# Memory heads of a hybrid encoder step: numerators and prompt state from high and low parts

## The chip, the cores and the metric

One NeuronCore of one Trainium2 chip runs the whole step. The metric is device microseconds for one execution of the program, the median of several runs.

## The reference

One layer of a streaming encoder. The new stream has 16 meta tokens and 256 frames (272 rows), eight running streams have 16 frames each (128 rows). The layer is `x + mix @ w_out`, then a squared-ReLU MLP; `mix` joins a differential attention and four mLSTM heads ("memory heads"). The change touches the memory heads alone:

```python
A = jnp.exp(D - mt[..., None]) * jnp.einsum('bthd,bshd->bhts', qb, kb)
num = (jnp.einsum('bhts,bshe->bthe', A, vb)
       + jnp.moveaxis(iw, 1, 2)[..., None] * jnp.einsum('bhed,bthd->bthe', C, qb))
den = jnp.maximum(jnp.abs(jnp.sum(A, axis=-1) + iw * jnp.einsum('bhd,bthd->bht', n, qb)), jnp.exp(-mt))
h = num / jnp.moveaxis(den, 1, 2)[..., None]
C_new = dec[..., None, None] * C + jnp.einsum('bhs,bshe,bshd->bhed', sw, vb, kb)
```

Head size is 128 for queries and keys, 256 for values. All data are fp32.

## The kernel before

All 400 rows (272 of the prompt, 128 of the streams) go through each weight once. A weight tile is split into a high part (ScalarE, `split_hi`, to fp32r) and a low part (VectorE, `split_lo`, the rest), and a product with activations, which are split as well, is three fp32r products: high by high, high by low, low by high (`mm_tile`, `mm_out`). `w_hi` and `w_lo` hold one tile of four quarters, so ScalarE is at most four quarters ahead of TensorE. A quarter (12 products in the input projection) is a *slot*.

The work of the memory heads is laid between these slots. `HEAD_AT` gives each step of a head a slot, `head_plan` moves it by 13 slots for each head, starting two slots into tile 42; every engine does its own part of a step when its loop comes to that slot, in the order of the list. ScalarE and VectorE do their slot's split first. The order on an engine is thus fixed; semaphores do the rest.

For one head: `rows` (VectorE turns keys and values, loaded as 32x32 blocks into `kv_blk`, to rows `kv_rows` = `k_rows`, `v_rows`; makes the weighted keys `k_swp`), `decay`, `scores` (TensorE), `expo` (ScalarE, exponentials in `expo`), `weigh` (VectorE multiplies `expo` by the scores and frees the banks of `sx`, `sy`), `cn` (TensorE, new states of the streams, `new_state`, which needs the bank of `sx`), `num` (TensorE, `numerators`), `hsum`/`hroot` (normalising), `cp` (TensorE, prompt state, `new_rest`), `og...` (output gate from `mo`), `hturn`, `gate`. `v_rows` has two columns of ones behind the 256 values, so a product also gives the sum: 258 columns (`DVX`). The products of `num` and `cp` are in fp32.

GpSimd (POOL) issues the loads of the heads, in order: blocks of head 0, then `load_C(0)`, `load_mo(0)`, `load_v_blocks(1)`, `load_mo(1)`, then for each head the stores of its states and the loads for later heads. `kv_blk` has two buffers. `load_mo(h)` fetches the rows of the output gate of head h. They are output tiles 40+2h and 41+2h of the input projection; VectorE writes such a tile to `stage`, and SyncE stores it to `mo_d` (semaphores `spilled0`, `spilled1`). SyncE's queue also holds the weight loads and the loads of state blocks (`C_blk`). `load_mo` begins with

```python
for i in range(2):
    e.wait_ge(S(f"spilled{i}"), 16 * (4 + h + 1))
```

Of the kernel before, what the change touches and what calls it, by code (L numbers as in the profile page):

```python
# [20 lines left out]
P = 128  # L21
# [7 lines left out]
NPR = META + SEQ  # L29
# [79 lines left out]
def w_parts(step):  # L109


    if is_pair(step):
# [164 lines left out]
def build(nc, x_prompt, x_sample, cache_k, cache_v, state_C, state_n, state_m, meta_tokens, rel_bias, norm1_g,  # L277
# [6 lines left out]
    with ctx:  # L284
# [110 lines left out]
        with ExitStack() as s:  # L395
            kv_blk = sb("kv_blk", [P, 2, 4, 12, 32], scope=s)
            cB = sb("cB", [P, NH, TOK], scope=s)
            gmask = sb("gmask", [P, 2, P], scope=s)
            bmask = sb("bmask", [P, BD], scope=s)
            n_blk = sb("n_blk", [P, BD * NH], scope=s)  # L400

            mo = sb("mo", [P, 2, 2, TOK], scope=s)
            og_abs = sb("og_abs", [P, 2, TOK], scope=s)
            kv_rows = sb("kv_rows", [P, 4, P + DVX], scope=s)
            k_rows, v_rows = kv_rows[:, :, 0:P], kv_rows[:, :, P:P + DVX]
            iwB = sb("iwB", [P, NH, NS], scope=s)
            h_rows = sb("h_rows", [P, 3, DV], scope=s)
# [6 lines left out]
            k_swp = sb("k_swp", [P, 3, P], scope=s)  # L414
            C_pout = sb("C_pout", [P, DV // 32, 32], scope=s)
# [305 lines left out]
        def _(e):  # L721
# [11 lines left out]
            dma(xn[0:TAIL, 3, later], x_prompt[0, 2 * P - META:SEQ, later], "x_small")  # L733
            e.memset(gw[:].bitcast(F32), 0.0).then_inc(S("gw_padded"), 1)
            e.tensor_copy(ones_r[:], ones[:]).then_inc(S("consts"), 1)
# [102 lines left out]
            def load_v_blocks(h):  # L838

                e.wait_ge(S("keys_out"), 16 * (h + 1))  # L840
                for i in range(2):
                    e.wait_ge(S(f"spilled{i}"), 16 * (h + 1))
                at, there = 3 * h * P * TOK, f"v_blk_in{h % 2}"
                for j in range(4):
                    rows = slice(32 * j, 32 * j + 32)
                    dma(kv_blk[rows, h % 2, 0], bass.AP(tensor=kv_d.tensor, offset=at + NPR + 32 * j,
                                                        ap=[[TOK, 32], [32 * TOK, 12], [1, 32]]), there)
                    for r in (1, 2):
                        dma(kv_blk[rows, h % 2, r], bass.AP(tensor=kv_d.tensor, offset=at + P * (r - 1) + 32 * j,
                                                            ap=[[TOK, 32], [32 * TOK, 12], [1, 32]]), there)  # L850
                dma(kv_blk[0:32, h % 2, 3, :, 0:TAIL], bass.AP(tensor=kv_d.tensor, offset=at + 2 * P,
                                                               ap=[[TOK, 32], [32 * TOK, 12], [1, TAIL]]), there)

            e.wait_ge(S("blocks_turned"), 4 * BD)
            e.memset(kv_blk[0:32, 0, 3, :, TAIL:32], 0.0).then_inc(S("v_blk_padded"), 1)
            load_v_blocks(0)
# [25 lines left out]

            e.memset(kv_blk[0:32, 1, 3, :, TAIL:32], 0.0).then_inc(S("v_blk_padded"), 1)
# [191 lines left out]
        def _(e):  # L1075
# [29 lines left out]
            def rows_and_gates(r):  # L1105
                square_rows(r)
                if r == 1:
                    e.wait_ge(S("gw_in"), 16)
                    e.wait_ge(S("gw_padded"), 1)
                    e.activation(gw_hi, gw_raw[:], ACT.Copy).then_inc(S("gw_hi_made"), 1)  # L1110
# [289 lines left out]
        def _(e):  # L1400
# [155 lines left out]
            for h in range(NH):  # L1556
                for t in range(2):
# [4 lines left out]
            e.tensor_copy(n_t[:, 0:PAST].rearrange("p (x r) -> p x r", r=32),  # L1562
                          bias_s[:, 0:PAST].rearrange("p (r x) -> p x r", x=8)).then_inc(S("bias_ordered"), 1)
            e.wait_ge(S("bias_ordered"), 1)
            e.tensor_copy(bias_s[:, 0:PAST], n_t[:, 0:PAST]).then_inc(S("bias_masked"), 1)
# [107 lines left out]
            def att_work():  # L1673

                for slot, what, n in ATT_PLAN:
# [11 lines left out]
                    elif what == "mask":  # L1687
                        e.memset(w_new[:], 0.0).then_inc(S("w_new_zero"), 1)
                        e.memset(q_pad[:, :, 1], 0.0).then_inc(S("w_new_zero"), 1)
                        e.wait_ge(S("w_new_zero"), 2)  # L1690
                        e.wait_ge(S("bias_masked"), 2)
                        e.wait_ge(S("lam_prod"), 3)
# [187 lines left out]
            def enter():  # L1880
                e.wait_ge(S("ml_in"), 16 * 15)
                done(e, ("o", STEPS[-1]))
                e.transpose(nT[:].rearrange("p b h -> p (b h)"), n_blk[:]).then_inc(S("seq_paired"), 1)
                e.memset(kv_rows[:, 3], 0.0).then_inc(S("pads_zero"), 1)
# [17 lines left out]
            def head_work():  # L1902
                for slot, what, h in HEAD_PLAN:
# [9 lines left out]
                    elif what == "rows":  # L1913
                        if h:
                            done(e, ("cp", h - 1))
                        e.wait_ge(S(f"v_blk_in{h % 2}"), 16 * 13 * (h // 2 + 1))
                        e.wait_ge(S("v_blk_padded"), h % 2 + 1)
                        e.transpose(kv_rows[0:32, 3, 0:P + DV], kv_blk[0:32, h % 2, 3].rearrange("p i t -> p (i t)"))
                        e.transpose(kv_rows[:, 0:3, 0:P + DV],
                                    kv_blk[:, h % 2, 0:3].rearrange("p r i t -> p r (i t)")).then_inc(S("v_turned"), 1)  # L1920
# [3 lines left out]
                        ts(k_swp[0:TAIL, 2], k_rows[0:TAIL, 3], cols[0:TAIL, 1, 3, h:h + 1], None, ALU.mult)  # L1924
                    elif what == "decay":
# [146 lines left out]
        def _(e):  # L2072
# [41 lines left out]
            for k in range(KT):  # L2114
# [3 lines left out]
                if k == KT // 2 - 1:  # L2118
                    e.wait_ge(S("consts"), 4)
                    e.wait_ge(S("diag_made"), 2)  # L2120
# [12 lines left out]
            def qk_sums(t, q):  # L2133
# [4 lines left out]
                elif q == 1:  # L2138
                    if u == 0:
                        e.wait_ge(S("consts"), 4)  # L2140
                    e.wait_ge(S("n_low"), u + 1)
# [105 lines left out]


            def numerators(h):
                read_out(e, ("sx", h), ("sy", h))  # L2250
                e.wait_ge(S("v_turned"), h + 1)
                e.wait_ge(S("states_turned"), 4 * h + 4)
                e.wait_ge(S("q_iw_made"), h + 1)
                s_cols, late, tail = expo[:, 0:P], EXPO_LATE, EXPO_TAIL
                b = fill(e, ("num", 0, h))
                mm(b[:, 0:DVX], s_cols, v_rows[:, 0], True, False)
                for x in range(2):
# [7 lines left out]
                mm(b[:, 0:DVX], expo[:, 2 * P:3 * P], v_rows[:, 1], True, False)  # L2265
                mm(b[:, 0:DVX], expo[:, late + P:late + 2 * P], v_rows[:, 2], False, False)
                filled(mm(b[:, 0:DVX], expo[:, tail:tail + P], v_rows[:, 3], False, True), ("num", 2, h))

# [154 lines left out]
```

## Time and profile before

| | us |
|---|---|
| median of 3 runs | 1729.21 (1729.02 to 1730.05) |
| the profiled execution | 1731.61 |
| its span, first to last instruction | 1729.8 |
| TensorE busy in it | 1721.6 (100%) |
| VectorE, ScalarE, GpSimd busy | 905.6, 654.4, 405.3 |

The profile is of one execution. Its span leaves out what lies before the first and behind the last instruction. Busy time of TensorE (PE) is that of its records, which overlap; steps between starts say more than durations. POOL is GpSimd, DVE VectorE, ACT ScalarE, SP SyncE; a name behind "<-" in brackets is what ended an idle time.

### The profile page before, as it was taken

What the parts mean: (1) busy time and instruction counts of PE and PEld (TensorE: products, weight loads), DVE (VectorE), ACT (ScalarE), POOL (GpSimd) and SP (SyncE); (2) the same over time, 40 slices, a digit from 0 to 9 for tenths busy, and PEclk for the clock granted to TensorE, in tenths of its full rate; (3) what the DMA queues carried; (4) which work ended last, traced back from release to release, by engine and by line L of the source; (5) the groups of instructions that cost most, each with busy time, mean ns of one, the idle gap of its engine ahead of it and who ended that gap; (6) DMA issues with size and microseconds to landing.
All of it is one profiled execution on the core that took longest, in us unless ns stands there. A gap on an engine that the chain in (4) does not pass through costs nothing.

```text
span 1729.8 us, 24600 instructions
## 1 busy us (share of the span) xinstructions
PE 1721.6 (100%) x8414; PEld 1465.8 (85%) x8414; DVE 905.6 (52%) x1669; ACT 654.4 (38%) x1224; POOL 405.3 (23%) x596
## 2 busy tenths in 40 slices
PE   9999999999999999999999999999999999999999
PEld 8999999999987878888888888887888888888887
DVE  5634776655687666545433554343465334456333
ACT  5324754444444444333332333232333332333332
POOL 2721010002451253433000343000343100234100
PEclk9999999999999999999999999999999999999999
DMA  8775479999898586665344565444556444555542
GB/s 193 201 171 150 129 175 219 220 205 218 238 257 260 154 215 204 176 185 162 123 131 123 164 184 175 128 127 124 159 166 183 140 132 121 163 166 170 173 144 97
DMA packets 295939, 295.18 MB, mean 171 GB/s; under 512 B 97184, under 2 KB 202716, under 8 KB 295836
## 3 DMA queue, kind: packets, MB, share of 16 engines
q1 hardware_dynamic: 255606, 222.91, 47.0%
q0 software_dynamic: 25168, 67.06, 14.9%
q10 hardware_dynamic: 15062, 3.86, 1.1%
q8 instruction: 62, 1.02, 0.2%
q14 instruction: 41, 0.34, 0.1%
HBM read 261.51 MB, written 38.02 MB: 173 GB/s over the span
## 4 chain that ended last, share of the span: by engine, by line
PE 96%; DVE 2%; issue 1%; DMA 1%; POOL 0%; ACT 0%; ACTq 0%; DVEq 0%; POOLq 0%
PE bank L674 9%; PE bank L633 9%; PE bank L675 9%; PE bank L634 9%; PE bank L632 9%; PE bank L673 9%; PE acc L534 8%; PE acc L535 7%; PE acc L536 7%; PE bank L2074 3%; PE ssb L632 2%; PE ssb L633 2%; PE ssb L634 2%; PE ssb L673 2%; PE ssb L674 2%; PE ssb L675 2%
## 5 line engine op out<-in xcount | busy, mean ns | idle before, releaser
L514 DVE TENSOR_TENSOR w_lo<-raw,w_hi 128x512 fp32r<-128x512 f32 x768 | 537.7, 706 | 754.5 <-ACT w_hi L505 753.7
L505 ACT ACTIVATE w_hi<-raw 128x512 fp32r<-128x512 f32 x768 | 482.7, 631 | 956.1 <-PE acc L536 189.6
L534 PE MATMUL acc<-a_hi,w_hi 128*128 128x400 f32 (+1 forms) x768 | 267.4, 348 | 0.2 <-DVE w_lo L514 0.2
L535 PE MATMUL acc<-a_lo,w_hi 128*128 128x400 f32 (+1 forms) x768 | 262.9, 342 | 0.0
L536 PE MATMUL acc<-a_hi,w_lo 128*128 128x400 f32 (+1 forms) x768 | 262.4, 342 | 0.0
L632 PE MATMUL bank<-w_hi,x2g_hi 128*128 128x512 f32 x640 | 252.0, 394 | 1.4 <-issue 1.4
L613 POOL DMA_DIRECT2D u_turned<-m x192 | 123.8, 652 | 552.9 <-DVE m L2017 552.1
L674 PE MATMUL bank<-w_lo,a_hi 128*128 128x512 f32 x640 | 253.0, 395 | 0.0
L633 PE MATMUL bank<-w_lo,x2g_hi 128*128 128x512 f32 x640 | 252.8, 395 | 0.0
L675 PE MATMUL bank<-w_hi,a_lo 128*128 128x512 f32 x640 | 252.6, 395 | 0.0
L634 PE MATMUL bank<-w_hi,x2g_lo 128*128 128x512 f32 x640 | 252.2, 394 | 0.0
L673 PE MATMUL bank<-w_hi,a_hi 128*128 128x512 f32 x640 | 252.1, 394 | 0.0
L534 PEld LDWEIGHTS acc<-a_hi,w_hi 128*128 128x128 f32 x768 | 144.2, 188 | 4.0 <-issue 2.4
L632 PEld LDWEIGHTS bank<-w_hi,x2g_hi 128*128 128x128 f32 x640 | 120.4, 188 | 29.5 <-issue 1.8
L536 PEld LDWEIGHTS acc<-a_hi,w_lo 128*128 128x128 f32 x768 | 144.8, 189 | 0.0
L535 PEld LDWEIGHTS acc<-a_lo,w_hi 128*128 128x128 f32 x768 | 144.3, 188 | 0.3
L675 PEld LDWEIGHTS bank<-w_hi,a_lo 128*128 128x128 f32 x640 | 120.7, 189 | 27.7
L674 PEld LDWEIGHTS bank<-w_lo,a_hi 128*128 128x128 f32 x640 | 120.3, 188 | 28.0
L673 PEld LDWEIGHTS bank<-w_hi,a_hi 128*128 128x128 f32 x640 | 120.4, 188 | 27.8
L634 PEld LDWEIGHTS bank<-w_hi,x2g_lo 128*128 128x128 f32 x640 | 120.6, 188 | 27.6
L633 PEld LDWEIGHTS bank<-w_lo,x2g_hi 128*128 128x128 f32 x640 | 120.3, 188 | 27.6
L943 POOL TENSOR_TENSOR a_lo<-stage,a_hi 128x384 fp32r<-128x384 f32 x64 | 71.7, 1150 | 121.4 <-ACT a_hi L1359 121.4
(351 smaller groups left out, 1819.4 us busy)
## 6 DMA issues: line engine op xcount, KB each, us to landing
raw<-in_w_up SPq DMA_DIRECT2D x128, 512.0 KB, 3.8
raw<-in_w_down SPq DMA_DIRECT2D x128, 512.0 KB, 3.8
raw<-in_w_in SPq DMA_DIRECT2D x94, 512.0 KB, 4.7
raw<-in_w_out SPq DMA_DIRECT2D x32, 512.0 KB, 6.0
u_turned<-m POOLq DMA_DIRECT2D x192, 64.0 KB, 2.9
stage<-u_turned POOLq DMA_DIRECT2D x16, 768.0 KB, 6.0
vc<-in_cache_v POOLq DMA_DIRECT2D x32, 256.0 KB, 7.0
kc<-in_cache_k SPq DMA_DIRECT2D x128, 64.0 KB, 3.7
```

Source lines behind the costliest of these rows:

```text
L505: e.activation(w_hi[:, q], raw[:, slot, 4 * (q % 2):4 * (q % 2) + 4, :], ACT.Copy).then_inc(hi_ready, 1)
L514: e.tensor_tensor(w_lo[:, q], raw[:, slot, 4 * (q % 2):4 * (q % 2) + 4, :], w_hi[:, q].bitcast(F32), ALU.subtract).then_inc(lo_ready, 1)
L534: e.matmul(out, w_hi[:, q, kk], hi[:, k, at], start=k == 0, stop=False, skip_group_check=True)
L535: e.matmul(out, w_hi[:, q, kk], lo[:, k, at], start=False, stop=False, skip_group_check=True)
L536: last = e.matmul(out, w_lo[:, q, kk], hi[:, k, at], start=False, stop=k == KT - 1, skip_group_check=True)
L613: e.dma_start(bass.AP(tensor=u_turned_d.tensor, offset=(b % 2) * 4 * P * 3 * P + Y_STARTS[r] - META + 32 * a, ap=[[3 * P, 32], [32 * 3 * P ...
L632: e.matmul(to, x2g_hi[:, k, rows], hi_w, start=k == 0, stop=False, skip_group_check=True)
L633: e.matmul(to, x2g_hi[:, k, rows], lo_w, start=False, stop=False, skip_group_check=True)
L634: last = e.matmul(to, x2g_lo[:, k, rows], hi_w, start=False, stop=k == KT - 1, skip_group_check=True)
L673: e.matmul(out, a_hi[:, k, rows], hi_w, start=k == 0, stop=False, skip_group_check=True)
L674: e.matmul(out, a_hi[:, k, rows], lo_w, start=False, stop=False, skip_group_check=True)
L675: last = e.matmul(out, a_lo[:, k, rows], hi_w, start=False, stop=k == KT - 1, skip_group_check=True)
```

## The change

The five prompt products of `numerators` and the three of `new_rest` no longer run in fp32: each becomes three fp32r products of high and low parts (`in_parts`). The product with the streams' rows and those with the states (`C_T`, `swm`) stay in fp32. The parts are made per head: `kv_hi` (ScalarE, `v_hi` and `k_swp_hi`), `expo_hi` (ScalarE), `expo_lo` (VectorE), and `v_lo`, `k_swp_lo` (GpSimd, at the head of its per-head loop). `numerators` waits for `kv_lo` and `expo_low` at its start. `kv_blk` has one buffer: the blocks of head h+1 are loaded by GpSimd behind the low parts of head h. A few semaphores are joined to make room.

```diff
-HEAD_AT = (("rows", 0), ("decay", 0), ("scores", 1), ("expo", 1), ("ksw", 1), ("weigh", 3), ("cn", 4),
+HEAD_AT = (("rows", 0), ("decay", 0), ("scores", 1), ("expo", 1), ("ksw", 1), ("kv_hi", 2), ("weigh", 3),
+           ("expo_hi", 4), ("expo_lo", 4), ("cn", 4),
...
-            kv_blk = sb("kv_blk", [P, 2, 4, 12, 32], scope=s)
+            kv_blk = sb("kv_blk", [P, 4, 12, 32], scope=s)
...
             load_C(0)
             load_mo(0)
-            load_v_blocks(1)
             load_mo(1)
             for h in range(NH):
 
+                if h:
+                    done(e, ("cp", h - 1))
+                e.wait_ge(S("head_hi"), 2 * h + 1)
+                e.tensor_tensor(v_lo[:], v_rows[:, 1:4], v_hi[:].bitcast(F32), ALU.subtract).then_inc(S("kv_lo"), 1)
+                e.tensor_tensor(k_swp_lo[:], k_swp[:], k_swp_hi[:].bitcast(F32), ALU.subtract).then_inc(S("kv_lo"), 1)
+                if h + 1 < NH:
+                    e.wait_ge(S("v_turned"), h + 1)
+                    load_v_blocks(h + 1)
                 read_out(e, ("cn", h, 3))
...
                 if h + 2 < NH:
 
-                    e.wait_ge(S("v_turned"), h + 1)
-                    load_v_blocks(h + 2)
                     read_out(e, ("hT", 0, h), ("hT", 1, h))
                     load_mo(h + 2)
...
+                    elif what == "kv_hi":
+                        e.wait_ge(S("k_swp_made"), h + 1)
+                        e.activation(v_hi[:], v_rows[:, 1:4], ACT.Copy)
+                        e.activation(k_swp_hi[:], k_swp[:], ACT.Copy).then_inc(S("head_hi"), 1)
+                    elif what == "expo_hi":
+                        read_out(e, ("sx", h), ("sy", h))
+                        if h:
+                            e.wait_ge(S("og_log"), h)
+                        e.activation(expo_hi[:], expo[:, P:], ACT.Copy).then_inc(S("head_hi"), 1)
...
+                    elif what == "expo_lo":
+                        read_out(e, ("sx", h), ("sy", h))
+                        e.wait_ge(S("head_hi"), 2 * h + 2)
+                        if h:
+                            done(e, ("hT", 1, h - 1))
+                        tt(expo_lo[:], expo[:, P:], expo_hi[:].bitcast(F32), ALU.subtract).then_inc(S("expo_low"), 1)
...
+            def in_parts(out, held, rows, first, last):
+
+                (held_hi, held_lo), (rows_hi, rows_lo) = held, rows
+                mm(out, held_hi, rows_hi, first, False)
+                mm(out, held_hi, rows_lo, False, False)
+                return mm(out, held_lo, rows_hi, False, last)
+
             def numerators(h):
-                read_out(e, ("sx", h), ("sy", h))
-                e.wait_ge(S("v_turned"), h + 1)
+                e.wait_ge(S("kv_lo"), 2 * h + 1)
+                e.wait_ge(S("expo_low"), h + 1)
                 e.wait_ge(S("states_turned"), 4 * h + 4)
...
-                mm(b[:, 0:DVX], expo[:, P:2 * P], v_rows[:, 1], True, False)
-                filled(mm(b[:, 0:DVX], expo[:, late:late + P], v_rows[:, 2], False, True), ("num", 1, h))
+                in_parts(b[:, 0:DVX], weights(P), values(1), True, False)
+                filled(in_parts(b[:, 0:DVX], weights(late), values(2), False, True), ("num", 1, h))
...
             def new_rest(h):
                 b = fill(e, ("cp", h))
+                e.wait_ge(S("kv_lo"), 2 * h + 2)
                 for r in range(1, 4):
-                    mm(b[:, 0:DVX], k_swp[:, r - 1], v_rows[:, r], r == 1, r == 3)
+                    in_parts(b[:, 0:DVX], (k_swp_hi[:, r - 1], k_swp_lo[:, r - 1]), (v_hi[:, r - 1], v_lo[:, r - 1]), r == 1, r == 3)
```

On GpSimd, where it enters the heads, these stood before (`L723` is the helper that issues a DMA; the waits are named by semaphore):

```order
L723 DMA mo<-mo_d 128x2x400 [waits spilled1,spilled0]
L723 DMA kv_blk<-kv_d 32x12x32 [waits spilled1,spilled0,keys_out]
L723 DMA kv_blk<-kv_d 32x12x32 x11
L723 DMA kv_blk<-kv_d 32x12x16
L723 DMA mo<-mo_d 128x2x400 [waits spilled1,spilled0]
L723 DMA out<-C_rows 128x8x128 [waits bank_free3]
```

and these stand there now:

```order
L732 DMA mo<-mo_d 128x2x400 [waits spilled1,spilled0] x2
L900 TENSOR_TENSOR v_lo<-kv_rows,v_hi 128x774 [waits head_hi]
L901 TENSOR_TENSOR k_swp_lo<-k_swp,k_swp_hi 128x384
L732 DMA kv_blk<-kv_d 32x12x32 [waits spilled0,spilled1,keys_out,v_turned]
L732 DMA kv_blk<-kv_d 32x12x32 x11
L732 DMA kv_blk<-kv_d 32x12x16
L732 DMA out<-C_rows 128x8x128 [waits bank_free3]
```

The loads of the gate rows of heads 0 and 1 now follow each other, the two subtractions of head 0 come behind both, and the blocks of head 1 behind these.

On TensorE, at the numerators of head 0, this stood before (the bank named first in a row is where the sums go):

```order
L2074 MATMUL bank<-kv_rows,expo 128x258 [waits states_turned,q_iw_made,v_turned,bank_free4,bank_free3]
L2074 MATMUL bank<-C_T,q_iw 32x258 x8
L2074 MATMUL bank<-kv_rows,expo 128x258 [waits bank_free0]
L2074 MATMUL bank<-kv_rows,expo 128x258
L2074 MATMUL bank<-kv_rows,expo 128x258 [waits bank_free1]
```

and this is the beginning of what stands there now:

```order
L2105 MATMUL bank<-kv_rows,expo 128x258 [waits q_iw_made,states_turned,bank_free4,expo_low,kv_lo]
L2105 MATMUL bank<-C_T,q_iw 32x258 x8
L2105 MATMUL bank<-v_hi,expo_hi 128x258 [waits bank_free0]
L2105 MATMUL bank<-v_lo,expo_hi 128x258
L2105 MATMUL bank<-v_hi,expo_lo 128x258
```

The first row of the step, which is still an fp32 product, now carries the waits for `kv_lo` and `expo_low`.

On ScalarE, between the exponentials of head 0 and the sums of its numerators, the splits of the weights now have the copies between them:

```order
L1282 ACTIVATE expo<-expo,row_cols 16x16
L514 ACTIVATE w_hi<-raw 128x512 [waits w_used,raw_landed0]
L1287 ACTIVATE v_hi<-kv_rows 128x774 [waits k_swp_made]
L1288 ACTIVATE k_swp_hi<-k_swp 128x384
L514 ACTIVATE w_hi<-raw 128x512 [waits w_used,raw_landed0]
L514 ACTIVATE w_hi<-raw 128x512 [waits w_used,raw_landed1]
L1293 ACTIVATE expo_hi<-expo 128x640 [waits bank_free4,bank_free3]
L514 ACTIVATE w_hi<-raw 128x512 [waits w_used,raw_landed1]
```

Before, the five splits of this stretch followed each other with nothing between them.

## Rows read from the trace of the kernel before

**Rows 1.** The page: busy time by engine, and the chain that ended last.
```profile
PE 1721.6 (100%) x8414; PEld 1465.8 (85%) x8414; DVE 905.6 (52%) x1669; ACT 654.4 (38%) x1224; POOL 405.3 (23%) x596
...
PE 96%; DVE 2%; issue 1%; DMA 1%; POOL 0%; ACT 0%; ACTq 0%; DVEq 0%; POOLq 0%
```

**Rows 2.** Stretch of head 0: window, length, busy us and instructions of each engine.
```profile
453.00:475.00 22.00, 21.54 (x139) 19.56 (x138) 12.85 (x42) 9.18 (x21) 8.10 (x13) 1.00 0.95 246
```

**Rows 3.** TensorE in order of time, heads 0 and 1: start, length, instruction.
```profile
453.72 1.15 PE L2074 MATMUL bank<-k_sw,kv_rows 32*128 32x256 f32 x16 [0.47 <-DVE expo L1810]
...
459.09 0.60 PE L2074 MATMUL bank<-kv_rows,expo 128*128 128x258 f32 x2
...
460.63 2.44 PE L2074 MATMUL bank<-kv_rows,expo 128*128 128x258 f32 x10
...
465.00 1.47 PE L2074 MATMUL bank<-kv_rows,k_swp 128*128 128x258 f32 x6
466.31 0.28 PE L2074 MATMUL bank<-swm,kv_rows 128*128 128x8 f32 x2
...
494.97 0.60 PE L2074 MATMUL bank<-kv_rows,expo 128*128 128x258 f32 x2
```

**Rows 4.** TensorE in order of time, first and last of twelve products at the end.
```profile
1725.17 0.28 PE L689 MATMUL ssb<-w_hi,a_hi 128*128 128x256 f32 x1
...
1726.45 0.28 PE L691 MATMUL acc<-w_hi,a_lo 128*128 128x256 f32 x1
```

**Rows 5.** GpSimd in order of time, loads of the heads.
```profile
448.29 7.96 POOL L723 DMA_DIRECT2D kv_blk<-kv_d  x13
467.61 0.72 POOL L723 DMA_DIRECT2D mo<-mo_d  x1 [11.36 <-DMA mo_d<-stage]
...
493.42 0.72 POOL L723 DMA_DIRECT2D mo<-mo_d  x1 [7.05 <-DMA mo_d<-stage]
```

**Rows 6.** SyncE in order of time; then DMA issues of 440 to 500: count, size, us to landing.
```profile
459.06 0.59 SPq L1023 DMA_DIRECT2D C_blk<-state_blocks  x1
459.69 1.21 SPq L991 DMA_DIRECT2D mo_d<-stage  x1
...
481.90 0.41 SPq L991 DMA_DIRECT2D mo_d<-stage  x1
...
kv_blk<-kv_d POOLq DMA_DIRECT2D x24, 48.0 KB, 6.0
...
mo_d<-stage SPq DMA_DIRECT2D x5, 200.0 KB, 7.3
```

**Rows 7.** GpSimd's subtractions in the MLP: shortest, median and longest in ns.
```profile
L943 POOL TENSOR_TENSOR a_lo<-stage,a_hi x64: 1007/1065/1487, 710.7 to 1616.7; 128x384 fp32r<-128x384 f32 x64
```

**Rows 8.** ScalarE in order of time.
```profile
451.15 1.14 ACT L505 ACTIVATE w_hi<-raw 128x512 fp32r<-128x512 f32 x2
...
473.50 0.88 ACT L1292 ACTIVATE og_abs<-og_abs 128x800 f32<-128x800 f32 x1
474.26 0.63 ACT L505 ACTIVATE w_hi<-raw 128x512 fp32r<-128x512 f32 x1
...
487.62 0.63 ACT L505 ACTIVATE w_hi<-raw 128x512 fp32r<-128x512 f32 x1 [0.48 <-PE acc L536]
...
495.77 1.75 ACT L1317 ACTIVATE a_hi<-zt 128x384 fp32r<-128x384 f32 x4
```

**Rows 9.** VectorE in order of time.
```profile
453.43 0.15 DVE L1810 TENSOR_TENSOR expo<-expo,bank 16x16 f32<-16x16 f32 x1
...
457.92 0.69 DVE L514 TENSOR_TENSOR w_lo<-raw,w_hi 128x512 fp32r<-128x512 f32 x1 [2.19 <-ACT w_hi L505]
...
481.79 0.56 DVE L1918 STREAM_TRANSPOSE kv_rows<-kv_blk 32x384 f32<-32x384 f32 x1
```

**Rows 10.** TensorE in order of time, the kernel's first 13 us.
```profile
1.69 6.47 PE L2099 MATMUL acc<-ones 128*128 128x512 f32 x8 [1.69 <-POOL ident L728]
8.09 0.23 PE L2081 MATMUL bank<-ident,g_rows 16*128 16x16 f32 x1
...
10.05 1.88 PE L2099 MATMUL acc<-ones 128*128 128x512 f32 x4
11.77 1.91 PE L2094 MATMUL bank<-ident,xn 128*128 128x128 f32 x16
```

More of the change, by code:

```diff
@@ L402, in build @@
             mo = sb("mo", [P, 2, 2, TOK], scope=s)
+            with ExitStack() as s_n:
+                expo_hi = sb("expo_hi", [P, 5 * P], F32R, scope=s_n)
             og_abs = sb("og_abs", [P, 2, TOK], scope=s)
@@ L406, in build @@
             iwB = sb("iwB", [P, NH, NS], scope=s)
+            with ExitStack() as s_n:
+                expo_lo = sb("expo_lo", [P, 5 * P], F32R, scope=s_n)
             h_rows = sb("h_rows", [P, 3, DV], scope=s)
@@ L414, in build @@
             k_swp = sb("k_swp", [P, 3, P], scope=s)
+            k_swp_hi = sb("k_swp_hi", [P, 3, P], F32R, scope=s)
+            k_swp_lo = sb("k_swp_lo", [P, 3, P], F32R, scope=s)
+            v_hi = sb("v_hi", [P, 3, DVX], F32R, scope=s)
+            v_lo = sb("v_lo", [P, 3, DVX], F32R, scope=s)
             C_pout = sb("C_pout", [P, DV // 32, 32], scope=s)
@@ L842, in load_v_blocks @@
                     e.wait_ge(S(f"spilled{i}"), 16 * (h + 1))
[L843 removed]
+                at, there = 3 * h * P * TOK, "v_blk_in"
                 for j in range(4):
                     rows = slice(32 * j, 32 * j + 32)
[L846 removed]
+                    dma(kv_blk[rows, 0], bass.AP(tensor=kv_d.tensor, offset=at + NPR + 32 * j,
                                                         ap=[[TOK, 32], [32 * TOK, 12], [1, 32]]), there)
                     for r in (1, 2):
[L849 removed]
+                        dma(kv_blk[rows, r], bass.AP(tensor=kv_d.tensor, offset=at + P * (r - 1) + 32 * j,
                                                             ap=[[TOK, 32], [32 * TOK, 12], [1, 32]]), there)
[L851 removed]
+                dma(kv_blk[0:32, 3, :, 0:TAIL], bass.AP(tensor=kv_d.tensor, offset=at + 2 * P,
                                                                ap=[[TOK, 32], [32 * TOK, 12], [1, TAIL]]), there)
             e.wait_ge(S("blocks_turned"), 4 * BD)
[L855 removed]
+            e.memset(kv_blk[0:32, 3, :, TAIL:32], 0.0).then_inc(S("v_blk_padded"), 1)
             load_v_blocks(0)
@@ L1915, in head_work @@
                             done(e, ("cp", h - 1))
-                        e.wait_ge(S(f"v_blk_in{h % 2}"), 16 * 13 * (h // 2 + 1))
-                        e.wait_ge(S("v_blk_padded"), h % 2 + 1)
-                        e.transpose(kv_rows[0:32, 3, 0:P + DV], kv_blk[0:32, h % 2, 3].rearrange("p i t -> p (i t)"))
+                            e.wait_ge(S("kv_lo"), 2 * h)
+                        e.wait_ge(S("v_blk_in"), 16 * 13 * (h + 1))
+                        e.wait_ge(S("v_blk_padded"), 1)
+                        e.transpose(kv_rows[0:32, 3, 0:P + DV], kv_blk[0:32, 3].rearrange("p i t -> p (i t)"))
                         e.transpose(kv_rows[:, 0:3, 0:P + DV],
-                                    kv_blk[:, h % 2, 0:3].rearrange("p r i t -> p r (i t)")).then_inc(S("v_turned"), 1)
+                                    kv_blk[:, 0:3].rearrange("p r i t -> p r (i t)")).then_inc(S("v_turned"), 1)
                         e.wait_ge(S("v_turned"), h + 1)
@@ L2246, in _ @@
             side.finish()
+            def in_parts(out, held, rows, first, last):
[3 more added lines that the diff above has]
+                return mm(out, held_lo, rows_hi, False, last)
             def numerators(h):
-                read_out(e, ("sx", h), ("sy", h))
-                e.wait_ge(S("v_turned"), h + 1)
+                e.wait_ge(S("kv_lo"), 2 * h + 1)
+                e.wait_ge(S("expo_low"), h + 1)
                 e.wait_ge(S("states_turned"), 4 * h + 4)
                 e.wait_ge(S("q_iw_made"), h + 1)
-                s_cols, late, tail = expo[:, 0:P], EXPO_LATE, EXPO_TAIL
+                weights = lambda at: (expo_hi[:, at - P:at], expo_lo[:, at - P:at])
+                values = lambda r: (v_hi[:, r - 1], v_lo[:, r - 1])
+                late, tail = EXPO_LATE, EXPO_TAIL
                 b = fill(e, ("num", 0, h))
-                mm(b[:, 0:DVX], s_cols, v_rows[:, 0], True, False)
+                mm(b[:, 0:DVX], expo[:, 0:P], v_rows[:, 0], True, False)
                 for x in range(2):
@@ L2261, in numerators @@
                 b = fill(e, ("num", 1, h))
-                mm(b[:, 0:DVX], expo[:, P:2 * P], v_rows[:, 1], True, False)
-                filled(mm(b[:, 0:DVX], expo[:, late:late + P], v_rows[:, 2], False, True), ("num", 1, h))
+                in_parts(b[:, 0:DVX], weights(P), values(1), True, False)
+                filled(in_parts(b[:, 0:DVX], weights(late), values(2), False, True), ("num", 1, h))
                 b = fill(e, ("num", 2, h))
-                mm(b[:, 0:DVX], expo[:, 2 * P:3 * P], v_rows[:, 1], True, False)
-                mm(b[:, 0:DVX], expo[:, late + P:late + 2 * P], v_rows[:, 2], False, False)
-                filled(mm(b[:, 0:DVX], expo[:, tail:tail + P], v_rows[:, 3], False, True), ("num", 2, h))
+                in_parts(b[:, 0:DVX], weights(2 * P), values(1), True, False)
+                in_parts(b[:, 0:DVX], weights(late + P), values(2), False, False)
+                filled(in_parts(b[:, 0:DVX], weights(tail), values(3), False, True), ("num", 2, h))
             def turn_heads(h):
```

19 lines of the change are left out of this document (10 added, 9 removed).

## The prediction

> **What bounds the kernel now.** I read the engines' shares and the chain first, then the stretch that the change touches, then the queues in it. TensorE is busy for the whole span and 96% of the chain that ended last is its own work [rows 1], so an edit is worth what it adds to or takes from TensorE's row of products: its work there, and any place where it has to wait. In the stretch of head 0 it is busy 21.54 of 22.00 us [rows 2]; the idle rest is one wait of 0.47 us, ahead of the state products at 453.72, for the weighing on VectorE [rows 3].
>
> **What the products give.** A product of 258 columns in fp32 stands as two records in the trace (five products of the numerators are the ten records from 460.63). Three products of the prompt state take 465.00 to 466.31, 0.437 us each [rows 3]. What replaces one is three fp32r products. The nearest row is the last piece of the kernel, 128x256 in fp32r with another weight tile for each: from the first start at 1725.17 to the twelfth at 1726.45 are eleven steps, 0.116 us each [rows 4], so 0.117 us at 258 columns and 0.352 us for three. The saving is 0.085 us at most; I take 0.08, since the change of type between neighbours stays where it was or moves along. Eight products of a head change (two and three in the numerators, three in the state), 32 in all: **2.5 us less**, between 2.2 and 2.8. That the weight load of one is hidden behind the product of the last is in those 0.116 us.
>
> **What the parts cost on the path: GpSimd.** The numerators now wait for kv_lo, which GpSimd raises behind v_lo. Ahead of v_lo(0) on that in-order queue stands the load of head 1's gate rows (load_mo(1)), and that waits for the stores ("spilled") of output tiles 42 and 43. Before, nothing urgent stood behind it. The rows of GpSimd say when it gets through: after the thirteen key-block loads from 448.29 it idles 11.36 us until the stored tile has landed, and issues the load at 467.61, in 0.72 us [rows 5]. SyncE had issued that store at 459.69, right behind a 1 MB block of states [rows 6], and it can't go sooner, since TensorE finishes that tile only one slot ahead of the numerators. TensorE starts the numerators at 459.09 [rows 3]. So v_lo(0) can't start before 468.33, nine microseconds after TensorE wants it, and head_hi, its own wait, is long up.
>
> Its duration: GpSimd's subtraction of 128x384 takes 1.007 to 1.487 us, median 1.065 [rows 7]. For 774 columns that is 2.15 us by columns and less by the share of fixed time; I take 2.0, bounds 1.5 to 3.0, and 0.1 us for the semaphore. The whole chain also comes later by a delay that ScalarE brings (1.15 us, next part), because SyncE's store hangs on TensorE's slots. TensorE then resumes at 467.61 + 1.15 + 0.72 + 2.0 + 0.1 = 471.6 instead of 459.09: **12.5 us more** up to that point. Bounds: the landing is set by 1.7 MB in front of and in the store; the median of the five stores of this stretch is 7.3 us [rows 6], tile 43's own is near it. Without the key-block packets beside them some could go faster; 2.5 us sooner is my lower end (10.0), 1.2 us later with a v_lo at its upper bound the upper one (13.7).
>
> **ScalarE.** kv_hi puts two copies, 774 and 384 columns, between two splits of weights that now run without a break from 451.15. A pass of 800 columns starts 0.76 us ahead of the next work, four of 384 take 1.75 us [rows 8]; together 1.15 us. The second split is late by that, then w_lo, then the weighing at 453.43 on VectorE [rows 9], whose end the state products already wait for [rows 3]. So 1.15 us of delay at head 0, contained in the 12.5. In head 1 the same split had 0.48 us to spare (487.62, [rows 8]), which leaves 0.67 us; **0.65 us more**, between nothing (if TensorE's own wait there is not yet binding) and 0.67. In heads 2 and 3 the weighing comes one slot earlier, ahead of kv_hi, and I cost it at nothing.
>
> expo_hi on ScalarE (640 columns, some 0.65 us) and expo_lo on VectorE (some 0.8 us) are costed at nothing: VectorE idles 2.19 us before its split at 457.92 [rows 9], and in head 0 the numerators wait for v_lo anyway. Without that cover they would put off the numerators by about 1.5 us a head. The key blocks in one buffer: head 1's load moves behind v_lo and k_swp_lo, so it is issued from about 472.7 to 480.7 and has landed by 487 (6.0 us, [rows 6]). VectorE turns these blocks at 481.79 [rows 9], with everything 15 us later near 497: ten microseconds of room, nothing.
>
> **The clock.** During that wait TensorE does nothing for 11 us; no such gap stands in the trace of before. What a burst after idle time costs is seen only at the start: eight records of the same fp32 product take 1.69 to 8.09, 6.40 us, and four later ones 10.05 to 11.77, 1.72 us [rows 10]. At the later pace eight would take 3.44 us, so the first burst lost 2.96 us: it ran at the lower of the two levels, 1.2 GHz, for most of its length. I take **3.0 us more** for the first work behind the wait, and nothing as the lower bound, since a gap in mid-kernel may not bring the clock down. The Trainium skill, TensorE: Matmul & The Clock Gate, section HAM oscillation, says that it does: TensorE is throttled again when it waits too long for data, and the next burst starts at half the clock. By that rule the sum holds; without it, it would be 3.0 us less.
>
> **Head 1.** The same queue order can bite again: load_mo(2) waits for tile 45 and stands ahead of v_lo(1). Work behind head 0 is late by 12.5 + 3.0 - 0.6 = 14.9 us. SyncE issued that store at 481.90 [rows 6], so about 496.8; GpSimd got through 11.5 us behind it (493.42, [rows 5]), with the key blocks on the same DMA engines, and 7.9 us behind it for tile 43. That gives 504.7 to 508.3 for the load and 507.5 to 511.1 for v_lo(1). TensorE comes to these numerators at 494.97 [rows 3] plus 15.5, or 510.5. So nothing, 0.6 us at worst. For heads 2 and 3 the tiles are out well before.
>
> **The sum.** 12.5 + 0.65 + 3.0 - 2.5 = 13.65 us more. The profiled execution took 1731.61 us (span 1729.8), so its like would be 1745.3; the median of the runs shown is 2.4 us lower, 1729.21, and gives 1742.9.
>
> **The rivals.** (a) The numerators don't wait: v_lo(0) is done when TensorE comes. For it: GpSimd is idle and v_lo is short. Then only ScalarE's delays and the products count, 1729.2 + 1.15 + 0.65 - 2.5 = 1728.5, no change by what a measurement can tell (0.2%, 3.5 us), or 1726.7 if those delays vanish too, still within it. It decides at GpSimd's gate load: it would have to be through by 458.1 (460.2 less 2.1), which is ahead of SyncE's issue of the store at 459.69. Only a queue that runs out of order could do it. (b) The wait is there, the clock stays up: 1739.9. For it: nothing in this trace shows a fall; against it: the first burst, and 11 us is far longer than any gap there. (c) Head 1 waits as well, since its store lands as late as before or later: 0.6 to 3 us, 1743.5 to 1746. (d) The three products are not one-pass at this width: each would take as long as an fp32 one, 64 more at 0.437 us, 28 us, some 1771. The 0.116 us of [rows 4] speaks against it.
>
> **How the numbers follow.** Forecast 0.70; (b) 0.14; (c) 0.10; (a) 0.04; (d) 0.02. The predicted time is that of the forecast. Its own range is 1740 to 1745 by the bounds of landing, v_lo and the saving; taking in (b) with a landing 2.5 us sooner, and (c), it becomes 1737.8 to 1746.2. Slower by over 0.2% are the forecast, (b), (c) and (d): 0.95 with a little left for a shortened wait; no change 0.03; faster 0.02, for (a) with a larger saving than I see.
>
> **What would show it.** In the profile of the changed kernel: an idle time of 10 to 12 us of TensorE ahead of the first numerators, with GpSimd's v_lo as its releaser, and the gate load right ahead of v_lo on GpSimd behind a wait for the stored tile; the idle before the state products of head 0 up from 0.47 us to about 1.6; the first products behind the long wait at twice their usual steps, and a granted clock below 1 there; triples of fp32r products at 0.35 us; no wait of VectorE for the key blocks. It is wrong if v_lo(0) stands ahead of the gate load in time, if that load gets through well before 465, or if a later stage gives the time back, which a TensorE without idle time elsewhere leaves no room for.

## The result and the profile after

The changed kernel takes 1743.39 us (median of six runs, 1741.62 to 1744.89), the kernel before 1729.61 us beside it (1729.02 to 1730.67): a ratio of 1.0075, interval 1.0065 to 1.0086. It is slower by 13.8 us by the medians, by 13.0 by the ratio. The prediction said 1742.9, in a range of 1737.8 to 1746.2. The total is close; as the rows show, two of its steps missed, in part against others that were set too high.

The page of the changed kernel (span 1741.7 us, profiled execution 1743.48 us), busy times and the chain that ended last, against [rows 1]:

```profile
PE 1722.3 (99%) x8446; PEld 1467.7 (84%) x8446; DVE 912.6 (52%) x1673; ACT 661.4 (38%) x1236; POOL 416.4 (24%) x603
...
PE 96%; DVE 2%; issue 1%; ACT 1%; DMA 0%; POOL 0%; SPq 0%; ACTq 0%; DVEq 0%; POOLq 0%
```

TensorE still bounds the kernel, so these 13 us must stand in its row as waits or as slower work. TensorE of the changed kernel in order of time, heads 0 and 1 (start, length, instruction, and in brackets the idle time before it and what ended it), against [rows 3]:

```profile
454.82 1.15 PE L2105 MATMUL bank<-k_sw,kv_rows 32*128 32x256 f32 x16 [1.61 <-DVE expo L1832]
...
472.36 1.23 PE L2105 MATMUL bank<-kv_rows,expo 128*128 128x258 f32 x2 [10.46 <-POOL v_lo L900]
...
475.99 0.42 PE L2105 MATMUL bank<-v_hi,expo_lo 128*128 128x258 f32 x1
476.20 0.42 PE L2105 MATMUL bank<-v_hi,expo_hi 128*128 128x258 f32 x1
...
477.56 0.28 PE L2105 MATMUL bank<-v_hi,expo_hi 128*128 128x258 f32 x1
...
480.03 0.28 PE L2105 MATMUL bank<-v_hi,k_swp_hi 128*128 128x258 f32 x1
...
506.01 1.15 PE L2105 MATMUL bank<-k_sw,kv_rows 32*128 32x256 f32 x16 [1.53 <-DVE expo L1832]
...
511.41 0.60 PE L2105 MATMUL bank<-kv_rows,expo 128*128 128x258 f32 x2
```

Three things can be read here. The numerators of head 0 start 13.27 us later than before (459.09 to 472.36) behind an idle time of 10.46 us that GpSimd's v_lo ends. The steps from one fp32r product to the next are 0.21 us right behind that wait and 0.118 us later, where the row at 477.56 belongs. And both state products wait longer for VectorE's weighing: 1.61 us in head 0, 0.47 before, and 1.53 us in head 1, where the profile of before shows no idle time. The numerators of head 1 (last row) have none ahead of them.

What the ten microseconds hang on stands in two queues. GpSimd of the changed kernel in order of time, against [rows 5]:

```profile
470.00 0.71 POOL L732 DMA_DIRECT2D mo<-mo_d  x1 [21.12 <-DMA mo_d<-stage]
470.73 1.57 POOL L900 TENSOR_TENSOR v_lo<-kv_rows,v_hi 128x774 fp32r<-128x774 f32 x1
472.25 1.00 POOL L901 TENSOR_TENSOR k_swp_lo<-k_swp,k_swp_hi 128x384 fp32r<-128x384 f32 x1
...
501.61 0.71 POOL L732 DMA_DIRECT2D mo<-mo_d  x1 [10.60 <-DMA mo_d<-stage]
503.28 1.55 POOL L900 TENSOR_TENSOR v_lo<-kv_rows,v_hi 128x774 fp32r<-128x774 f32 x1 [0.96 <-ACT k_swp_hi L1288]
```

SyncE's own queue, the store of that tile, against [rows 6]:

```profile
462.28 1.10 SPq L1004 DMA_DIRECT2D mo_d<-stage  x1
```

GpSimd had nothing to do for 21 us, and v_lo(0) still could not start, because the load of head 1's gate rows stood ahead of it in the queue and waited for a stored tile. The store was issued 2.59 us later than before (459.69), the load 2.39 us later (467.61).

ScalarE's two copies and the granted clock explain why the store came later. ScalarE of the changed kernel, against [rows 8]:

```profile
451.70 0.84 ACT L1287 ACTIVATE v_hi<-kv_rows 128x774 fp32r<-128x774 f32 x1
452.44 0.51 ACT L1288 ACTIVATE k_swp_hi<-k_swp 128x384 fp32r<-128x384 f32 x1
452.86 1.13 ACT L514 ACTIVATE w_hi<-raw 128x512 fp32r<-128x512 f32 x2
```

Five stretches of the changed kernel (window, length, then busy time and instructions of TensorE, its weight loads, VectorE, ScalarE and GpSimd, the granted clock, the DMA share and GB/s):

```profile
456.40:459.70 3.30, 3.30 (x12) 3.30 (x11) 1.18 (x3) 0.00 (x0) 0.00 (x0) 0.50 0.37 110
459.80:466.40 6.60, 2.10 (x12) 1.77 (x11) 4.11 (x9) 1.26 (x2) 0.00 (x0) 1.00 0.61 156
466.60:472.30 5.70, 0.00 (x0) 0.00 (x0) 0.00 (x0) 0.00 (x0) 2.28 (x3) 0.50 0.47 141
472.40:476.80 4.40, 4.40 (x24) 2.46 (x25) 0.22 (x1) 0.00 (x0) 4.40 (x7) 0.50 0.40 97
477.00:480.00 3.00, 3.00 (x22) 3.00 (x21) 1.07 (x7) 1.21 (x6) 3.00 (x6) 1.00 0.44 81
```

The copies begin 1.16 us before the second split of weights (451.70 to 452.86), and the state products start 1.10 us later than before (454.82 against 453.72). Then comes what the prediction did not have: in this execution, from 456.4 to 459.7 the granted clock is 0.50, the 1.2 GHz level, after a wait of only 1.61 us. Ten products of that stretch come 0.32 us apart, where it is 0.17 us behind it, so the tile's last slot takes 1.5 us more, and that is the other half of the store's 2.59 us. The second stretch at 0.50 is the one foreseen: it begins in the long wait and lasts to 476.8.

By the end of the heads (TensorE's start on `hturn` of head 3) 14.78 us are gone: 582.30 before, 597.08 after. The spans differ by 11.9 us only. Of the 2.9 us between, 2.46 are two idle times of TensorE behind the heads that the profile of before has and the one of after lacks ("issue" means that the profile shows nothing that the engine waited for):

```profile
636.35 0.50 PE L579 MATMUL bank<-w_hi,a_hi 128*128 128x512 f32 x1 [1.06 <-DVE w_lo L514]
...
1192.65 0.49 PE L632 MATMUL bank<-w_hi,x2g_hi 128*128 128x512 f32 x1 [1.40 <-issue]
```

The second stands at a turn of the MLP's loop. Idle times there come and go from kernel to kernel, as the experiments show, and they blur whole times by one to three microseconds. The profiled execution of before, 1731.61 us, is itself 2.0 us above the median of its kernel. So the stages are compared at the end of the heads.

### The profile page after: what moved, and what is told of

It is laid out like the page before. It is cut to its first block, busy times and chain, and to the rows that moved or that the text cites. A ratio compares the mean times of both kernels' runs of the same rounds, so it can differ in the third digit from the quotient of the medians.

```text
span 1741.7 us, 24705 instructions
## 1 busy us (share of the span) xinstructions
PE 1722.3 (99%) x8446; PEld 1467.7 (84%) x8446; DVE 912.6 (52%) x1673; ACT 661.4 (38%) x1236; POOL 416.4 (24%) x603
## 3 DMA queue, kind: packets, MB, share of 16 engines
q0 software_dynamic: 25168, 67.06, 14.6%
## 4 chain that ended last, share of the span: by engine, by line
PE 96%; DVE 2%; issue 1%; ACT 1%; DMA 0%; POOL 0%; SPq 0%; ACTq 0%; DVEq 0%; POOLq 0%
PE bank L683 9%; PE bank L642 9%; PE bank L684 9%; PE bank L643 9%; PE bank L682 9%; PE bank L641 8%; PE acc L543 7%; PE acc L545 7%; PE acc L544 7%; PE bank L2105 3%; PE ssb L641 2%; PE ssb L642 2%; PE ssb L643 2%; PE ssb L682 2%; PE ssb L683 2%; PE ssb L684 2%
```

## The experiments

**Theory.** The time is lost on GpSimd's queue: v_lo(0) stands behind a load that waits for a stored tile. The rest is the clock behind that wait, and the weighing, which comes late in both heads. **Rivals.** The parts themselves cost the time, wherever they stand; or the late weighing comes from ScalarE alone; or the clock takes nothing, and the products behind the wait are slow for another reason.

### 1. The gate load behind the low parts

The change stays, and only the load of the next head's gate rows moves behind v_lo, k_swp_lo and the next key blocks:

```
-            load_mo(1)
             for h in range(NH):
...
                     load_v_blocks(h + 1)
+                    if h:
+                        read_out(e, ("hT", 0, h - 1), ("hT", 1, h - 1))
+                    load_mo(h + 1)
...
-                if h + 2 < NH:
-                    read_out(e, ("hT", 0, h), ("hT", 1, h))
-                    load_mo(h + 2)
```

> GpSimd's gate load of the next head is moved behind v_lo, k_swp_lo and the key blocks; nothing else is changed. Theory (the low parts are held up by that load): the wait of 10.5 us ahead of the numerators of head 0 is gone, and with it the low clock behind it. What stays is the wait ahead of the state products of heads 0 and 1 (1.1 and 1.6 us more than before; at head 0 up to 1 us more again, since v_lo now runs there beside VectorE's split), perhaps 1.5 us of low clock, less 2.4 us of products: 1730 to 1732.5 us. Rival (the parts themselves, or the one buffer for the key blocks, cost the time): 1740 us or more.

Measured: 1731.94 us, ratio to before 1.001 (1.0001 to 1.0019). By the ratios, 1.7 us are left of 13.0: this order alone takes the rest away. TensorE of this kernel:

```profile
456.71 1.15 PE L2103 MATMUL bank<-k_sw,kv_rows 32*128 32x256 f32 x16 [2.50 <-DVE expo L1830]
...
463.63 0.60 PE L2103 MATMUL bank<-kv_rows,expo 128*128 128x258 f32 x2
...
495.18 1.15 PE L2103 MATMUL bank<-k_sw,kv_rows 32*128 32x256 f32 x16 [1.53 <-DVE expo L1830]
```

The numerators (second row) have no wait ahead of them any more. But the state products of head 0 wait 2.50 us now, more than in the changed kernel, where v_lo came later. Its VectorE and its GpSimd say why:

```profile
454.44 1.63 DVE L523 TENSOR_TENSOR w_lo<-raw,w_hi 128x512 fp32r<-128x512 f32 x1 [0.98 <-ACT w_hi L514]
```

```profile
453.97 1.56 POOL L899 TENSOR_TENSOR v_lo<-kv_rows,v_hi 128x774 fp32r<-128x774 f32 x1 [3.42 <-ACT k_swp_hi L1286]
```

VectorE's split of 128x512 takes 0.69 us alone, and 1.63 us while GpSimd subtracts. The weighing is queued behind it. So the late weighing has two causes, ScalarE's copies and this hold-up; the next kernel takes the hold-up away, the one after it both. The low clock that was expected behind this wait is there as well (a stretch in the columns of the five above):

```profile
457.90:461.20 3.30, 3.30 (x11) 3.30 (x12) 1.56 (x3) 0.00 (x0) 3.30 (x7) 0.50 0.81 209
```

### 2. v_lo behind the weighing

Experiment 1, and GpSimd starts v_lo only when the scores, which the weighing reads, have been read out:

```
                 e.wait_ge(S("head_hi"), 2 * h + 1)
+                read_out(e, ("sx", h), ("sy", h))
                 e.tensor_tensor(v_lo[:], v_rows[:, 1:4], v_hi[:].bitcast(F32), ALU.subtract).then_inc(S("kv_lo"), 1)
```

> As the run with only the gate load moved (kv_hi stays in its slot), but GpSimd's v_lo also waits until the weighing has read its banks, so it no longer runs beside the split that the weighing follows. Theory (ScalarE's copies delay that split by 1.15 and 0.65 us, GpSimd's subtraction stretches it by about another 1 us): the idle time ahead of the state products falls from 2.8 to about 1.9 us between starts at head 0 and from 1.9 to about 1.0 at head 1, 1729 to 1730.3 us, unless the numerators then wait for v_lo. Rival (ScalarE's copies alone make these waits): both stay, 1731.9 us.

Measured: 1729.22 us, ratio 0.9994 (0.9985 to 1.0003). TensorE of this kernel:

```profile
454.91 1.15 PE L2104 MATMUL bank<-k_sw,kv_rows 32*128 32x256 f32 x16 [1.50 <-DVE expo L1831]
460.27 0.60 PE L2104 MATMUL bank<-kv_rows,expo 128*128 128x258 f32 x2
...
490.99 1.15 PE L2104 MATMUL bank<-k_sw,kv_rows 32*128 32x256 f32 x16 [0.71 <-DVE expo L1831]
```

The waits fall from 2.50 to 1.50 us in head 0 and from 1.53 to 0.71 in head 1. What is left is the delay by ScalarE's copies: 1.50 less the 0.47 of before is 1.03 us, and 0.71 in head 1 is near the 0.65 that the prediction gave it. That ScalarE alone makes the weighing late is refuted. The granted clock stays at 1.00 behind the wait of 1.50 us (455 to 460).

### 3. The copies behind the weighing as well

Experiment 1, with ScalarE's copies one slot later in the order of the head's steps:

```
-HEAD_AT = (..., ("kv_hi", 2), ("weigh", 3),
+HEAD_AT = (..., ("weigh", 3), ("kv_hi", 3),
```

> As the run with the gate load moved, and kv_hi one slot later on ScalarE, behind the split that the weighing waits for. Theory: the waits ahead of the state products of heads 0 and 1 fall back to what they were before (0.47 us and nothing), and only the saving of the products is left, 2.4 us: 1727 to 1728.5 us. Rival (not kv_hi but GpSimd's v_lo beside VectorE's split makes that wait): most of it stays, 1729 to 1732 us.

Measured: 1727.08 us, ratio 0.9983 (0.9974 to 0.9992), the fastest of all and 2.9 us ahead of the kernel before. TensorE and VectorE of this kernel:

```profile
453.72 1.15 PE L2103 MATMUL bank<-k_sw,kv_rows 32*128 32x256 f32 x16 [0.43 <-DVE expo L1830]
459.09 0.60 PE L2103 MATMUL bank<-kv_rows,expo 128*128 128x258 f32 x2
...
489.07 1.15 PE L2103 MATMUL bank<-k_sw,kv_rows 32*128 32x256 f32 x16
```

```profile
454.06 1.58 DVE L523 TENSOR_TENSOR w_lo<-raw,w_hi 128x512 fp32r<-128x512 f32 x1
455.55 1.64 DVE L1953 TENSOR_TENSOR expo_lo<-expo,expo_hi 128x640 fp32r<-128x640 f32 x1
```

State products and numerators of head 0 stand at the very times of before (453.72, 459.09 in [rows 3]), and head 1 no longer waits. VectorE's subtractions are held beside v_lo here too, 1.58 us instead of 0.69, but now they stand behind the weighing, where nothing waits for them. The heads end at 580.12 instead of 582.30.

### 4. The products undone, the parts kept

Experiment 3 with the fp32 products of before; the high and low parts are made and not used:

```
-                    in_parts(b[:, 0:DVX], (k_swp_hi[:, r - 1], k_swp_lo[:, r - 1]), (v_hi[:, r - 1], v_lo[:, r - 1]), r == 1, r == 3)
+                    mm(b[:, 0:DVX], k_swp[:, r - 1], v_rows[:, r], r == 1, r == 3)
```

and so for the numerators' five.

> As the run with both orders mended, but the eight products of a head are in fp32 again; the parts are still made and not used. Theory (32 products save 0.075 us each): 2.4 us more than that run, 1729.5 us, or the kernel before. Rival (what that run gains over the kernel before comes from elsewhere, such as the moved key blocks or gate loads): 1727 us, as with the parts.

Measured: 1730.52 us, ratio 0.9999 (0.999 to 1.0008), 2.8 us more than experiment 3 by the two ratios; the heads end 2.24 us later (582.36 against 580.12). So the three-product form is worth its 2.2 to 2.8 us, and the parts themselves, put in this place, cost nothing that can be measured.

### 5. The wait by itself

The kernel before, without any of the change. GpSimd raises a flag behind the gate load of head 1 (by moving a small memset there), and the numerators of head 0 wait for it:

```
-            e.memset(kv_blk[0:32, 1, 3, :, TAIL:32], 0.0).then_inc(S("v_blk_padded"), 1)
...
             load_mo(1)
+            e.memset(kv_blk[0:32, 1, 3, :, TAIL:32], 0.0).then_inc(S("v_blk_padded"), 1)
...
                 read_out(e, ("sx", h), ("sy", h))
+                if h == 0:
+                    e.wait_ge(S("v_blk_padded"), 2)
```

> The kernel before, with nothing of the change but the order: a small memset on GpSimd is moved behind the load of head 1's gate rows, and the first numerators wait for it. Theory: TensorE waits from 459.1 until that load is through, at about 468.5 us, and pays some 2 us of low clock behind it: 1740.5 to 1742 us. Rival (the load is not what holds the numerators): 1729.6 us, or up to 1731.

Measured: 1742.18 us, ratio 1.0068 (1.0052 to 1.0083), 0.2 us above the expected range. GpSimd and TensorE of this kernel, and TensorE's first stretch behind the wait:

```profile
468.85 0.72 POOL L723 DMA_DIRECT2D mo<-mo_d  x1 [11.24 <-DMA mo_d<-stage]
469.55 0.28 POOL L887 MEMSET kv_blk<- 32x192 f32 x1
```

```profile
470.04 1.20 PE L2074 MATMUL bank<-kv_rows,expo 128*128 128x258 f32 x2 [10.99 <-issue]
...
477.68 1.47 PE L2074 MATMUL bank<-kv_rows,k_swp 128*128 128x258 f32 x6
```

```profile
470.00:473.60 3.60, 3.56 (x19) 1.60 (x20) 0.22 (x1) 0.00 (x0) 1.73 (x2) 0.50 0.82 230
```

The profile names no releaser of TensorE's wait ("issue"), but the memset ends 0.2 us before TensorE starts. By the ratios, the wait on this queue alone gives 11.8 us of the 13.0. From the first numerators to the prompt state it is 7.64 us instead of 5.91 (459.09 to 465.00), at a granted clock of 0.50 and with the old products: 1.73 us of clock, with no part of the change there.

### 6 and 7. TensorE kept busy in the wait

If the clock costs something, work that holds TensorE busy during the wait gives it back. Eleven products of ones in the changed kernel, twelve in the kernel of experiment 5, into a bank that the numerators overwrite:

```
             def numerators(h):
+                if h == 0:
+                    b = fill(e, ("num", 0, h))
+                    for n in range(11):
+                        e.matmul(b[:], ones[:], ones[:]..., start=True, stop=True, ...)
```

> The changed kernel with eleven fp32 products of ones (9.4 us at the full clock, not used by anything) ahead of the wait of the first numerators, so that TensorE doesn't stand idle there. Theory (the wait also brings the clock down, which costs 2.1 us behind it): 1741.0 to 1741.8 us, 1.6 to 2.4 us less than the changed kernel, and the products behind the wait at full pace. Rival (the clock is not the cause of the slow first products): no change, 1743 us.

> As the run of the kernel before with the wait alone, with twelve fp32 products of ones (10.2 us at the full clock, not used by anything) ahead of that wait. Nothing of the low parts is there, so nothing else moves behind it. Theory (the idle time brings the clock down and that costs 1.8 us behind it): 1740.0 to 1740.8 us, about 1.8 us less than with the wait alone, full pace in the first numerators. Rival (the clock is no part of the loss): 1742.2 us.

Measured: 1743.62 us, ratio 1.0077 (1.0061 to 1.0092), for the changed kernel with them; 1743.84 us, 1.0079 (1.0066 to 1.0093), for experiment 5 with them. Both expectations were 1.8 to 3.8 us too low, and by the whole times the clock would be worth nothing. The rows say otherwise. The stretch behind the wait in the changed kernel with them, and then in experiment 5 with them:

```profile
470.70:474.20 3.50, 3.48 (x33) 2.56 (x34) 0.44 (x2) 0.00 (x0) 3.50 (x6) 1.00 0.38 111
```

```profile
470.00:473.60 3.60, 3.60 (x29) 2.42 (x29) 0.44 (x2) 0.00 (x0) 1.56 (x2) 1.00 0.90 247
```

The granted clock is 1.00, and from the numerators to the prompt state it is 5.66 us instead of 7.67, and 5.98 instead of 7.64. So 2.0 and 1.7 us do come back there. (In the changed kernel the numerators also start 1.65 us sooner, at 470.71: the clock stays at 1.00 behind the wait ahead of head 0's state products, which is 1.50 us here.) All this is lost again later, each time at another place. In the changed kernel with the products of ones it is head 1, on TensorE (with the stretch behind its wait), VectorE and GpSimd:

```profile
503.74 2.09 PE L2105 MATMUL bank<-k_sw,kv_rows 32*128 32x256 f32 x16 [2.91 <-DVE expo L1832]
```

```profile
503.40:510.10 6.70, 6.36 (x30) 5.65 (x31) 3.24 (x8) 0.78 (x2) 6.70 (x12) 0.50 0.76 188
```

```profile
500.04 3.06 DVE L523 TENSOR_TENSOR w_lo<-raw,w_hi 128x512 fp32r<-128x512 f32 x1 [0.98 <-ACT w_hi L514]
```

```profile
500.03 1.57 POOL L900 TENSOR_TENSOR v_lo<-kv_rows,v_hi 128x774 fp32r<-128x774 f32 x1
501.55 1.00 POOL L901 TENSOR_TENSOR k_swp_lo<-k_swp,k_swp_hi 128x384 fp32r<-128x384 f32 x1
```

With head 0 sooner, v_lo(1) and VectorE's split start within 0.01 us of each other, and VectorE is held until both of GpSimd's subtractions are through: 3.06 us. TensorE waits 2.91 us. The granted clock falls to 0.50, the state products take 2.09 us instead of 1.15, and from their start to the numerators of head 1 it is 8.32 us instead of 5.40. In experiment 5 with the products of ones the heads end 1.8 us sooner (593.24 against 595.02), and it goes at the MLP loop's turn:

```profile
1204.24 0.50 PE L632 MATMUL bank<-w_hi,x2g_hi 128*128 128x512 f32 x1 [2.64 <-DVE y_rows L2044]
```

In experiment 5 itself that idle time is 1.01 us. The granted clock stays at 1.00 in and behind the 2.64 us:

```profile
1201.70:1210.00 8.30, 5.76 (x25) 4.77 (x26) 3.83 (x6) 1.26 (x2) 0.00 (x0) 1.00 0.21 68
```

The clock also tells in the whole times. In experiment 7 the two executions of 1742.02 and 1742.47 us (the latter is the profiled one) have a mean granted clock of 1.000, the three of 1743.84 us and more have 0.999. Where it fell in those three is not known.

### 8. What the turn of the loop takes

Is it the length of the program that moves that idle time? Experiment 5 with 48 more waits on TensorE that are already met:

```
                 if h == 0:
+                    for n in range(48):
+                        e.wait_ge(S("v_blk_padded"), 1)
                     e.wait_ge(S("v_blk_padded"), 2)
```

> As the run of the kernel before with the wait alone, with 48 further waits on TensorE that are met long before, at the same place, so that they cost nothing there: only the program of TensorE is longer, as it is with the filler products. In the run with filler products the heads were through 1.7 us sooner, and an idle time of 3.0 us at the turn of the MLP's loop, put to issue by the profile, took that back. Theory (that idle time hangs on the length or place of TensorE's program): it is near 3 us here too, and the time 1743 to 1744.5 us. Rival (it has nothing to do with the program's length): 1.4 us as with the wait alone, 1741.5 to 1742.5 us.

Measured: 1743.98 us, ratio 1.0081 (1.0067 to 1.0095). The time is that of the theory, but the profile doesn't show the idle time at the turn that the theory needs (the expectation counts it from start to start: 3.0 us there is the idle time of 2.64 us in the row above, which the profile puts to VectorE and not to issue). It has one of 0.72 us elsewhere (ahead of the product at 695.82), and its state products of head 0 already start 1.61 us later than in experiment 5 (455.09 against 453.48). Neither theory is borne out, and what sets that idle time stays open. The intervals of experiments 5, 7 and 8 overlap: their whole times can't tell 1.7 us of clock, only the rows can.

## Why the prediction was right, and where it missed

All terms are read at the end of the heads, where the change costs 14.78 us.

- **The wait on GpSimd's queue: right in place and releaser.** It was set at 12.5 us and measured 13.27. Experiment 1 takes it away by an order alone, and experiment 5 makes it alone. Inside it two errors offset in part: the load came 2.4 us later where 1.15 was set, and v_lo took 1.57 us where 2.0 was.
- **The first miss: the delay that ScalarE brings, contained in the 12.5 us.** The delay itself was right (1.10 us against 1.15). The step from it to the store failed: "The whole chain also comes later by a delay that ScalarE brings" took the slots behind the state products at their old pace. In the profiled execution TensorE ran them at 1.2 GHz after waiting 1.61 us, which added 1.5 us. Of the six executions three, this one among them, have a mean granted clock of 0.996 and took 1743.48 to 1744.89 us; the other three have 0.997 and took 1741.62 to 1743.31 us, 1.45 us less on average. So this fall of the clock seems to come in some executions only; with one profile that is not shown.
- **The clock behind the long wait: right in kind, too large.** 3.0 us were taken from the kernel's first burst. Here it is 7.67 less 5.91, and 0.37 for the saving of the five products in it, 2.13 us; without the change 1.73. Part of the reason is that 5.7 us of the stretch at 0.50 lie inside the wait (466.6 to 472.3), where TensorE has nothing to slow down. Its lower bound of nothing is refuted by experiments 6 and 7. The Trainium skill, TensorE: Matmul & The Clock Gate, section HAM oscillation, says that TensorE is throttled again when it waits too long for data; the granted clock of 0.50 from 472.4 to 476.8 agrees.
- **The second miss: head 1.** 0.65 us were set, with 0.67 as the upper end; it is 1.57. The term counted ScalarE only, and that part was right, as experiment 2 shows (0.71 us). The rest is VectorE's split ahead of the weighing, which GpSimd's v_lo stretches. VectorE of the changed kernel, head 1, where the split at 502.01 stands ahead of v_lo (503.28) and the one at 503.69 beside it:

```profile
502.01 0.69 DVE L523 TENSOR_TENSOR w_lo<-raw,w_hi 128x512 fp32r<-128x512 f32 x1 [0.63 <-ACT w_hi L514]
503.69 1.70 DVE L523 TENSOR_TENSOR w_lo<-raw,w_hi 128x512 fp32r<-128x512 f32 x1 [0.98 <-ACT w_hi L514]
```

- **The products: right.** 2.5 us were set. From one 258-column product of fp32 to three of fp32r, 0.075 us each are saved, 2.4 us for 32; experiment 4 gives 2.24 us at the end of the heads and 2.8 by the ratios.
- **Costed at nothing, and right:** the numerators of head 1 (no wait ahead of them at 511.41), the key blocks in one buffer, expo_hi and expo_lo. In head 1 the working had more delay than there was: the store was issued at 496.74, where about 496.8 was set, but GpSimd got through 4.9 us behind it (501.61), not 7.9 to 11.5.

The measured terms, 13.27 + 2.13 + 1.57 - 2.4 = 14.6 us, leave 0.2 of the 14.78 unassigned. The forecast of 13.65 came near the medians' 13.8 partly by chance: the heads of the profiled execution cost 1.1 us more than it, and 1.0 us of their 14.78 does not stand in the medians. Executions whose clock did not fall behind the short wait and the idle times behind the heads can both make such a difference; no step foresaw either, and how much each takes is not shown.

Of the rivals, (a) is refuted by the 10.46 us of wait, (b) by the granted clock, (c) by the numerators of head 1, which did not wait, and (d) by the steps of 0.118 us from one fp32r product to the next.

## What to carry to other kernels

Before a step that the critical engine waits for is put on an engine that also issues transfers, read what stands ahead of it in that queue and what that waits for: here the same parts cost 13 us behind a load, and won 2.9 us with the load behind them and the copies one step later. A subtraction on GpSimd was free here only where VectorE's subtraction beside it was off the path. When the engine that bounds the kernel waits, add the slower products behind the wait to its price, and look at the clock even after a short wait: 1.61 us was enough in one execution here.

## What the runs showed of the hardware

- **GpSimd holds VectorE.** A VectorE subtraction of 128x512 takes 0.69 us alone. Beside one of GpSimd's it takes 1.58, 1.63 and 1.70 us, and 3.06 us where it started with the first of two. In each of these four rows it ended 0.54 to 0.56 us behind the end of the GpSimd subtraction that held it, which is most of its own 0.69 us. That GpSimd does this is shown by experiment 2: with v_lo moved away, the same split takes 0.69 us again (at 453.59). The Trainium skill, GPSIMD Engine Reference, section 1. Specifications, says that GpSimd shares its SBUF interfaces with VectorE, and contends with VectorE instructions that have two SBUF inputs; these rows agree.
- **The clock can fall after short waits, and their length alone does not decide.** The granted clock went to 0.50 behind waits of 1.61 us (the changed kernel) and 2.50 us (experiment 1), and by 503.4, before the wait of 2.91 us ended at 503.74, in experiment 6; the state products, which use 32 of the 128 rows, follow each. It did not fall behind waits of 1.50 and 1.53 us followed by the same products, nor in or behind the wait of 2.64 us in experiment 7, which products on all 128 rows follow. Executions of one kernel differ as well: in experiment 6 two have a mean granted clock of 0.998 and took 1744.10 and 1744.68 us, two have 0.999 and took 1742.17 and 1743.15 us. What tells these cases apart, these runs don't show.
